# Expert up products with the weights as the stationary operand: a two-layer mixture-of-experts decoder step

## What was changed

In the up product the weights become the stationary operand, in blocks of 128x128, and the 64 token columns are streamed: 64 matmuls with 64 columns for 16 with 512 columns. The result comes out with the hidden units on partitions, four blocks of 64 columns for each of W1 and W3 in one bank. SiLU and the product therefore work on 128x256 and write the down product's operand directly; the turn of the hidden rows and its copy are gone. The gate is multiplied into the rows of the down product, in the copy that empties their bank. The rounds for further tokens are changed alike.

```diff
--- before.py
+++ after.py
...
@@ -675,7 +673,7 @@
                 act.wait_ge(up_done, g + 1)
                 if not (isinstance(g, int) and g < 1):
                     act.wait_ge(hid_done, g)
-                nc.scalar.activation(act_b[0:C], B[1 + s][0:C], ACT.Silu).then_inc(act_done, 1)
+                nc.scalar.activation(act_b[:, 0:4 * C], B[1 + s][:, 0:4 * C], ACT.Silu).then_inc(act_done, 1)
 
             def further(e):
                 count = act.value_load(rounds[0:1, 0, bass.ds(e, 1)], min_val=0, max_val=CHUNKS - 1)
@@ -686,7 +684,7 @@
                         nc.scalar.activation(xe_more, B[6][:, :].rearrange("p (k t) -> p k t", k=KD), ACT.Copy)\
                             .then_inc(m_copied, 1)
                         act.wait_ge(m_up, first + c)
-                        nc.scalar.activation(act_more[0:C], B[7][0:C], ACT.Silu).then_inc(m_act, 1)
+                        nc.scalar.activation(act_more[:, 0:4 * C], B[7][:, 0:4 * C], ACT.Silu).then_inc(m_act, 1)
                 with act.Else():
                     pass
 
@@ -914,12 +912,14 @@
 
             def up(x, bank, w, begun):
 
-                for k in range(KD):
-                    for n in range(2):
-                        last = nc.tensor.matmul(bank[n * C:(n + 1) * C], x[:, k], w[:, n, k], start=(k == 0),
-                                                stop=(k == KD - 1))
-                        if begun and k == 0 and n == 0:
-                            last.then_inc(up_begun, 1)
+                for n in range(2):
+                    for f in range(4):
+                        at = (n * 4 + f) * C
+                        for k in range(KD):
+                            last = nc.tensor.matmul(bank[:, at:at + C], w[:, n, k, f * P:(f + 1) * P], x[:, k],
+                                                    start=(k == 0), stop=(k == KD - 1))
+                            if begun and k == 0 and n == 0 and f == 0:
+                                last.then_inc(up_begun, 1)
                 return last
 
             def down(h, bank, w):
@@ -935,13 +935,9 @@
                 pe.wait_ge(xe_copied, g + 1)
                 up(xe[s], B[1 + s], W13[s], True).then_inc(up_done, 1)
 
-            def do_hidden(g):
-                pe.wait_ge(hid_done, g + 1)
-                turn_rows(B[3], hid, 4).then_inc(ht_turned, 1)
-
             def do_down(g, s, n2):
                 pe.wait_ge(w2_ready[s], n2)
-                pe.wait_ge(ht_copied, g + 1)
+                pe.wait_ge(hid_done, g + 1)
                 down(hT[s], B[4 + s], W2[s]).then_inc(down_done, 1)
 
             def further(e, s):
@@ -954,8 +950,6 @@
                         pe.wait_ge(m_copied, first + c)
                         up(xe_more, B[7], W13[s], False).then_inc(m_up, 1)
                         pe.wait_ge(m_hid, first + c)
-                        turn_rows(B[6], hid_more, 4).then_inc(m_ht, 1)
-                        pe.wait_ge(m_htc, first + c)
                         down(hT_more, B[7], W2[s]).then_inc(m_down, 1)
                 with pe.Else():
                     pass
@@ -969,17 +963,14 @@
                     turn(e + (g0 + 1), 1 - s, it * 16 + (n + 16 + 16 * s))
                     if s == 0:
                         pe.wait_ge(cnt_set, l + 1)
-                    do_hidden(e + g0)
                     do_down(e + g0, s, it * 16 + (n + 16))
                     further(e, s)
             n += 16 * (E - 2) // 2
             do_up(g0 + E - 2, 0, 2 * n + 32)
             turn(g0 + E - 1, 1, n + 16)
-            do_hidden(g0 + E - 2)
             do_down(g0 + E - 2, 0, n + 16)
             further(E - 2, 0)
             do_up(g0 + E - 1, 1, 2 * n + 32)
-            do_hidden(g0 + E - 1)
             do_down(g0 + E - 1, 1, n + 16)
             further(E - 1, 1)
 
@@ -1280,21 +1271,18 @@
             dve.wait_ge(cnt_set, l + 1)
             g0 = E * l
 
-            def gate_hidden(e, g, s):
+            def gate_hidden(g, s):
                 dve.wait_ge(act_done, g + 1)
-                V.scalar_tensor_tensor(hid[0:C], act_b[0:C], gate[:, bass.ds(e, 1)], B[1 + s][C:2 * C], ALU.mult,
-                                       ALU.mult).then_inc(hid_done, 1)
-
-            def copy_hidden(g, s):
-                dve.wait_ge(ht_turned, g + 1)
-                V.tensor_copy(hT[s], B[3][:, 0:4 * C].rearrange("p (k t) -> p k t", k=4)).then_inc(ht_copied, 1)
-
-            def copy_y(g, s):
+                V.tensor_tensor(hT[s].rearrange("p k t -> p (k t)"), act_b[:, 0:4 * C], B[1 + s][:, 4 * C:8 * C],
+                                ALU.mult).then_inc(hid_done, 1)
+
+            def copy_y(e, g, s):
                 dve.wait_ge(down_done, g + 1)
                 if not (isinstance(g, int) and g < 2):
                     dve.wait_ge(y_summed, (g - 1) * 16)
                 for h in range(2):
-                    last = V.tensor_copy(ys[s][0:C, h * 512:(h + 1) * 512], B[4 + s][h * C:(h + 1) * C, :])
+                    last = V.tensor_scalar(ys[s][0:C, h * 512:(h + 1) * 512], B[4 + s][h * C:(h + 1) * C, :],
+                                           gate[:, bass.ds(e, 1)], None, ALU.mult)
                 last.then_inc(y_copied, 1)
 
             def further(e):
@@ -1303,29 +1291,25 @@
                 with dve.If(count > 0):
                     with dve.Fori(1, count + 1) as c:
                         dve.wait_ge(m_act, first + c)
-                        V.scalar_tensor_tensor(hid_more[0:C], act_more[0:C], gate[:, bass.ds(c * E + e, 1)],
-                                               B[7][C:2 * C], ALU.mult, ALU.mult).then_inc(m_hid, 1)
-                        dve.wait_ge(m_ht, first + c)
-                        V.tensor_copy(hT_more, B[6][:, 0:4 * C].rearrange("p (k t) -> p k t", k=4))\
-                            .then_inc(m_htc, 1)
+                        V.tensor_tensor(hT_more.rearrange("p k t -> p (k t)"), act_more[:, 0:4 * C],
+                                        B[7][:, 4 * C:8 * C], ALU.mult).then_inc(m_hid, 1)
                         dve.wait_ge(m_down, first + c)
                         for h in range(2):
-                            last = V.tensor_copy(ys_more[0:C, h * 512:(h + 1) * 512], B[7][h * C:(h + 1) * C, :])
+                            last = V.tensor_scalar(ys_more[0:C, h * 512:(h + 1) * 512], B[7][h * C:(h + 1) * C, :],
+                                                   gate[:, bass.ds(c * E + e, 1)], None, ALU.mult)
                         last.then_inc(m_y, 1)
                 with dve.Else():
                     pass
 
             for s in range(2):
-                gate_hidden(s, g0 + s, s)
-                copy_hidden(g0 + s, s)
-                copy_y(g0 + s, s)
+                gate_hidden(g0 + s, s)
+                copy_y(s, g0 + s, s)
                 further(s)
             with dve.Fori(0, (E - 2) // 2) as it:
                 for s in range(2):
                     e = it * 2 + s + 2
-                    gate_hidden(e, e + g0, s)
-                    copy_hidden(e + g0, s)
-                    copy_y(e + g0, s)
+                    gate_hidden(e + g0, s)
+                    copy_y(e, e + g0, s)
                     further(e)
 
             for i, (t0, m) in enumerate(TILES):
```

More of the change, by code:

```diff
@@ L199, in trunk_step @@
         act_b = part(dbuf, M0 + 4608, FE)
-        hid = part(dbuf, M0 + 5120, FE)
         act_more = part(dbuf, M0 + 5632, FE)
-        hid_more = part(dbuf, M0 + 6144, FE)
         hT = [part(dbuf, M0 + 6656 + s * 256, 4, C) for s in range(2)]
@@ L301, in trunk_step @@
         xg_ready, y_summed = [sem("xg_ready0"), sem("xg_ready1")], sem("y_summed")
-        xe_turned, xe_copied, up_done, act_done, hid_done, ht_turned, ht_copied, down_done, y_copied = (
-            sem(n) for n in ("xe_turned", "xe_copied", "up_done", "act_done", "hid_done", "ht_turned", "ht_copied",
+        xe_turned, xe_copied, up_done, act_done, hid_done, down_done, y_copied = (
+            sem(n) for n in ("xe_turned", "xe_copied", "up_done", "act_done", "hid_done",
                              "down_done", "y_copied"))
-        m_idx, m_xg, m_turned, m_copied, m_up, m_act, m_hid, m_ht, m_htc, m_down, m_y, m_summed = (
-            sem("more_" + n) for n in ("idx", "xg", "turned", "copied", "up", "act", "hid", "ht", "htc", "down", "y",
+        m_idx, m_xg, m_turned, m_copied, m_up, m_act, m_hid, m_down, m_y, m_summed = (
+            sem("more_" + n) for n in ("idx", "xg", "turned", "copied", "up", "act", "hid", "down", "y",
                                        "summed"))
```

## What the kernel has to compute

```python
def moe(x, r_w, r_b, w1, w3, w2):
    t = x.reshape(-1, D_MODEL)
    aff = jax.nn.sigmoid((t @ r_w).astype(jnp.float32))
    ...
    gates = jnp.einsum('tk,tke->te', w_sel, jax.nn.one_hot(idx, N_EXPERTS, dtype=jnp.float32))
    out = jnp.zeros(t.shape, jnp.float32)
    for e in range(N_EXPERTS):
        h = jax.nn.silu(t @ w1[e]) * (t @ w3[e])
        out = out + gates[:, e:e + 1] * (h @ w2[e]).astype(jnp.float32)
    return out.astype(x.dtype).reshape(x.shape)
```

## The kernel as it stood

| | before |
| --- | --- |
| time, median of 3 | 1258.48 us (1251.63 to 1263.7) |
| profiled execution: its time, span | 1245.97 us, 1244.3 us |
| mean granted TensorE clock | 0.876 |
| TensorE matmul busy (records) | 918.5 us, 74% (4426) |
| TensorE weight load busy | 459.3 us, 37% |
| VectorE, ScalarE, GpSimd busy | 344.5, 170.0, 165.1 us |
| moved by DMA | 279.27 MB, mean 224 GB/s |
| chain that ended last | PE 41%, DMA 36% (34% the expert weights), DVE 9% |
| up product, a record (L919) | 642 to 682 ns (1088 records) |
| down product, a record (L929) | 669 ns (544 records) |
| SiLU, 64x512 (L699) | 592 ns |
| gate and product, 64x512 (L1285) | 749 ns |

### One profiled run, no edit

How to read it: one execution, slowest core, us unless ns; L and a number is a source line. 1 busy time by engine, 2 the same in 40 slices (tenths; PEclk the granted TensorE clock), 3 DMA queues, 4 the chain that set the end, 5 groups by cost and what they waited for, 6 DMA issues and landing times.

```text
span 1244.3 us, 13498 instructions
## 1 busy us (share of the span) xinstructions
PE 918.5 (74%) x4426; PEld 459.3 (37%) x4427; DVE 344.5 (28%) x739; ACT 170.0 (14%) x319; POOL 165.1 (13%) x288
## 2 busy tenths in 40 slices
PE   2799689778687787746998784589788776866771
PEld 2565334523232222214655543244553222322220
DVE  0986335311111111114224422121521111111114
ACT  1000041211011001001113321111201100110000
POOL 1400000111202121123000002200011222122100
PEclk9899789598998888976899997799779899898986
DMA  7253370999979999977103102219316999999983
GB/s 233 55 136 95 124 281 35 311 291 352 375 249 356 357 380 366 372 233 250 51 12 124 38 23 63 85 59 347 119 32 227 347 370 378 362 366 363 373 296 93
DMA packets 136320, 279.27 MB, mean 224 GB/s; under 512 B 10476, under 2 KB 40408, under 8 KB 136261
## 3 DMA queue, kind: packets, MB, share of 16 engines
q1 hardware_dynamic: 118704, 237.85, 53.7%
q0 software_dynamic: 7808, 20.98, 6.9%
q10 hardware_dynamic: 9765, 19.87, 4.9%
HBM read 257.88 MB, written 18.03 MB: 222 GB/s over the span
## 4 chain that ended last, share of the span: by engine, by line
PE 41%; DMA 36%; DVE 9%; SPq 3%; issue 3%; ACT 3%; ACTq 3%; POOL 0%; DVEq 0%; POOLq 0%
DMA w<-in_e_w 34%; PE bank L919 5%; PE bank L852 4%; PE wide L745 3%; PE wide L919 3%; PE bank L929 3%; PE wide L852 2%; PE bank L745 2%; PE bank L1607 2%; PE bank L1508 2%; PE wide L891 1%; PE bank L1487 1%; PE bank L1659 1%; PE bank L760 1%; SPq L1349 1%
## 5 line engine op out<-in xcount | busy, mean ns | idle before, releaser
L919 PE MATMUL bank<-w,dbuf 128*64 128x512 f32 x576 | 150.3, 682 | 52.2 <-DMA w<-in_e_w 49.4
L929 PE MATMUL bank<-w,dbuf 128*64 128x512 f32 x544 | 142.2, 669 | 20.5 <-DVE dbuf L1290 19.5
L919 PE MATMUL wide<-w,dbuf 128*64 128x512 f32 x512 | 124.2, 642 | 40.8 <-DMA w<-in_e_w 40.8
L919 PEld LDWEIGHTS bank<-w,dbuf 128*64 128x64 f32 x576 | 45.7, 157 | 153.7 <-issue 137.7
L919 PEld LDWEIGHTS wide<-w,dbuf 128*64 128x64 f32 x512 | 39.6, 147 | 125.1 <-issue 119.8
L1297 DVE COPY dbuf<-bank 64x512 f32<-64x512 f32 x64 | 44.0, 688 | 142.2 <-PE bank L929 141.8
L929 PEld LDWEIGHTS bank<-w,dbuf 128*64 128x64 f32 x544 | 46.9, 152 | 90.3 <-issue 89.0
L414 POOL TENSOR_TENSOR spare<-spare 1x1 f32<-1x1 f32 x68 | 15.8, 232 | 465.1 <-DVE dbuf L1297 401.4
L454 POOL DMA_DIRECT2D w<-in_cache_kpe x64 | 35.2, 549 | 213.2 <-PE bank L1662 166.6
L1285 DVE SCALAR_TENSOR_TENSOR dbuf<-dbuf,gate,bank 64x512 f32<-64x512 f32 x16 | 12.0, 749 | 176.8 <-ACT dbuf L699 150.0
L1607 PE MATMUL bank<-ident,w 128*128 128x128 f32 (+1 forms) x192 | 33.8, 327 | 36.5 <-DMA w<-in_cache_ckv 29.3
(11 more groups left out here) (304 smaller groups left out, 1158.0 us busy)
## 6 DMA issues: line engine op xcount, KB each, us to landing
w<-in_e_w SPq DMA_DIRECT2D x96, 2048.0 KB, 16.6
dbuf<-in_a_w_pw SPq DMA_DIRECT2D x16, 512.0 KB, 5.6
w<-in_cache_ckv SPq DMA_DIRECT2D x64, 128.0 KB, 2.4
dbuf<-in_a_w_pw SPq DMA_DIRECT2D x1, 4096.0 KB, 14.1
dbuf<-in_b_w_o SPq DMA_DIRECT2D x1, 4096.0 KB, 12.7
dbuf<-in_b_w_uq SPq DMA_DIRECT2D x1, 3072.0 KB, 14.8
x_rows<-x_tok ACTq DMA_DIRECT2D x4, 512.0 KB, 2.6
sum_rows<-x_tok ACTq DMA_DIRECT2D x4, 512.0 KB, 6.8
```

Of the source, the lines that this page charges most:

```text
L919: last = nc.tensor.matmul(bank[n * C:(n + 1) * C], x[:, k], w[:, n, k], start=(k == 0), stop=(k == KD - 1))
L929: last = nc.tensor.matmul(bank[n * C:(n + 1) * C], h[:, k], w[:, k, n * 512:(n + 1) * 512], start=(k == 0), stop=(k == 3))
```

## On the chip

New time over old: 1.086, so slower.

| | before | after |
| --- | --- | --- |
| median of 4 | 1257.4 us (1251.63 to 1263.7) | 1364.17 us (1359.73 to 1373.4) |
| ratio, 95% interval | | 1.086 (1.078 to 1.094) |
| profiled execution: time, span | 1245.97, 1244.3 us | 1373.4, 1371.7 us |

The kernel became 8.6% slower, about 107 us. The prediction of 1320 us had the direction right, and the time lies inside its range of 1298 to 1390 us, 44 us above its likeliest value.

The account below looks back on a forecast made before the run. The prediction took most of the expert loop as bound by weight transfers, with TensorE becoming the limit by a little after the change. It summed 1258.5 + 61 to about 1320 us, range 1298 to 1390.

Parts of the forecast that it names:

- An up of 14.2 us, from the router's logits: Expert loop's up product: 128 records at 0.11 us, the 64 columns hidden behind the weight load, 7 us more than before.
- TensorE overtakes the transfers: Expert loop: an expert takes 19.3 us on TensorE, above the 18.46 us of its weight transfers, so TensorE becomes the limit.
- The sum of 61 us: Both layers' experts: 20 us over some 24 bound by transfers, plus about 41 us over eight already paced by TensorE.
- the eight where TensorE already set the pace: Three ups heading layer two, one or two and an overflow round in layer one, each layer's last expert: 5 us each.
- The clock: TensorE's clock in the ups: should it stay at half, an up takes 27 us, the kernel some 1750 us; 1 in 10.
- The strongest way to no loss: Up product: 64-column records pipeline at 0.055 us, an up stays 7.1 us, transfers keep the loop, about 1254 us.

## Afterwards

### Why the prediction was right in its direction and 44 us short

The main cause of the loss is that the up product of an expert (an "up") became bound by weight loads on TensorE. With the weights as the stationary operand it has 128 records, each with a 128x128 weight load, and a record takes 0.113 us at full clock (granted 1.00; half clock is 0.50): 14.45 us an up against 7.11 us before. Streaming the columns twice, 128 instead of 64 a record, left the up at 14.45 us, so the stream is not the limit. Nor is it a fixed cost of a record. In the kernel before, the router's logits stream 16 columns a record, and at half clock a record took 3.60/17 = 0.212 us with 128 weight columns and 1.79/16 = 0.112 us with 64 (window, TensorE busy, weight loads busy, clock, DMA share, GB/s):

```profile
889.80:891.70 1.90, 1.79 (x16) 1.69 (x16) 0.50 0.00 0
```

The second cause is the clock: five ups of the profiled execution ran at half clock nearly throughout, 26 to 27.6 us each, 63 us together beyond 14.45 us each. With the columns streamed twice, which let the clock come back inside such ups, the kernel took 1315.04 us instead of 1364.17 us. With half of the records and the columns streamed twice it took 1240.01 us, 0.987 of before: the transfers set the pace again, and there nothing else in the change costs time.

**An up of 14.2 us, from the router's logits.** Right: it took 14.45 us. The prediction took the interval of a record from a product with the same weight shape and only 16 streamed columns, 0.116 us at full clock, and let the 64 columns hide behind it. The sum for an expert, up, gap and down, was 14.2 + 1.4 + 3.65 = 19.3 us; it came to 14.45 + 1.01 + 3.65 = 19.11 us. The Trainium skill, page "TensorE: Matmul & The Clock Gate", section "LDWEIGHTS (loading the stationary operand)", gives the number of weight columns divided by 1.2 in nanoseconds, whatever the rows: an estimate of 107 ns for 128 columns. The trace agrees, with 113 ns at full clock.

**TensorE overtakes the transfers.** Right: the chain that ended last had 36% of transfers before and has 2% now, and regular experts follow each other at 19.11 us instead of 18.65 us on average.

**The sum of 61 us.** Near in size for what it covered, with terms that were off both ways. For each of some 24 experts bound by transfers it had 0.8 us, from a single interval of 18.46 us. The mean of twelve intervals was 18.65 us, so the cost was 19.11 - 18.65 = 0.46 us, some 11 us instead of 20. For each of the eight where TensorE already set the pace it had 5 us, with 3.5 us between up and down before. The gap was 2.78 us, so the cost was 14.45 - 7.11 - (2.78 - 1.01) = 5.57 us, some 45 us instead of 41. Together that is an estimate of 56 us. Of the 127.4 us between the profiled spans, 63 are half clock in the long ups and 7.48 are two stops of TensorE (4.66 and 2.82 us) that the sum did not have; 57 us remain. With the columns streamed twice the kernel took 1315.04 us beside 1250.33 us for the kernel before, 65 us more; in its profiled execution 8 us of that were still ups that began at half clock, and 9.62 us were stops.

**The clock.** This step failed. The prediction treated it as all or nothing: full clock everywhere, with nothing for it in the sum, or half everywhere and some 1750 us, with a chance of 1 in 10. What happened lies between, and cost 63 us. An up with 64 columns a record ran at 1.00 in twelve regular experts, and at 0.50 through 27.57 us of unbroken work after a stretch at 0.50. Of the five long ups two began a layer, behind small products at 0.50, and two followed the stops of TensorE. In the fifth, the second layer's round for an expert's tokens beyond 64, the clock fell from 1.00 to 0.50 within its first 2 us, with TensorE busy. No term of the prediction stood for such ups, so that the time lies inside its range is the width of the range and not its account.

The row that the prediction leaned on, a granted clock of 1.00 with TensorE busy for 2.13 of 4 us, showed a clock that does not fall; it said nothing on a clock that has to come back. The rows for that were in the trace of the kernel before too (window, busy time of TensorE, weight loads, VectorE, ScalarE, GpSimd, then clock, DMA share, GB/s):

```profile
903.00:912.40 9.40, 9.28 (x61) 7.99 (x61) 2.78 (x20) 0.00 (x0) 2.47 (x5) 0.50 0.21 56
914.30:923.60 9.30, 9.23 (x33) 2.78 (x34) 0.00 (x0) 1.31 (x3) 1.11 (x2) 0.77 0.12 31
```

The logits and the small products of the router ended at 0.50 ahead of each layer's first up, and these products did not bring it back in 9 us of work. The up of the kernel before, with 512 columns a record, did so inside its first product (9.17 us instead of 7.11 us). With the columns of the new up streamed twice the clock came back as well, and the first up of the second layer took 16.86 us instead of 27.57 us.

The Trainium skill, same page, section "Part 1: The HAM clock gate (the "warmup" mystery)", says that "the default state is throttled, and activity releases the throttle". The trace agrees for the up of the kernel before, which brought the clock back. It does not for the up cut to 16 columns a record: TensorE was busy for 355.98 of 357 us, at a granted clock of 0.61.

**The strongest way to no loss, records at their streaming time of 0.055 us.** It did not come about. A record took 0.113 us with 64 and with 128 columns.

What stays open: why TensorE stood still for 4.66 us ahead of the third up and for 2.82 us within the last one. The trace names no releaser, the second stop came after five records of a running product, and two packets of the instruction queue moved in the 16 us around each of the two. With the columns streamed twice the same two stops took 4.61 and 3.11 us. Both stops preceded an up at half clock, so the clock made them dear. That late instructions caused them is only argued and was not tried. Open too is why the clock fell in the second layer's round for further tokens and not in the first layer's, which ran the same code at 1.00 in 14.52 us. It is also argued, not shown, that the 14 us by which executions of the changed kernel differ are one long up more or less, which costs about 12.5 us.

### What to carry to other kernels

Before weights are made the stationary operand for a narrow stream, count weight loads: here 128 loads at 0.113 us stood against 32 long streams, and streaming 64 columns took no less time than 128. Then ask which products bring the clock back and which only keep it: a stage that starts behind idle time or small products needs, as far as these runs go, a dense one early or its own stream made wider. Here streaming columns that nobody reads took the loss from 8.6% to 5.2%.

### What the runs showed of the hardware that was not expected

The same stream of records ran at either clock for as long as it lasted: twelve experts at 1.00, with TensorE busy for 226.30 of 229 us, and 27.57 us at 0.50 without a break. With 16 columns a record the clock fell inside ups that began at full (22.2 to 25.3 us each), with 128 it rose inside ups that began at half (16.55 to 17.12 us). The loads were the same in all three.

Halving the records did not remove the loss: with half of them TensorE waited for weights, the clock fell in such waits, every second up took 13.91 us, and the kernel was still 3.7% slower than before. With its columns streamed twice as well it came level with it, 1.3% under.
